# A fused encoder block: the input projection and the gates all in three f32r products, in a new order, and the expert ranks placed inside the shared expert

**Profile.** How to read it: one execution, slowest core, us unless ns; L and a number is a source line. 1 busy time by engine, 2 the same in 40 slices (tenths; PEclk the granted TensorE clock), 3 DMA queues, 4 the chain that set the end, 5 groups by cost and what they waited for, 6 DMA issues and landing times.

```text
span 1292.5 us, 16958 instructions
## 1 busy us (share of the span) xinstructions
PE 1208.6 (94%) x5546; PEld 803.2 (62%) x5546; DVE 863.3 (67%) x1274; ACT 671.6 (52%) x1049; POOL 295.8 (23%) x281
## 2 busy tenths in 40 slices
PE   6999999699999999988999999999999999999198
PEld 3444447577776468545667676666766766666076
DVE  2201039745553633759889989989899899887785
ACT  3102143144442301126788788788887887886321
POOL 1001028910000000424232232322322323222110
PEclk9899999799998999989999999999999999999589
DMA  9400112130003011926899999999999999997781
GB/s 352 176 1 0 33 40 91 33 131 1 1 2 130 1 58 66 389 96 254 312 390 378 376 389 385 389 378 380 382 391 384 386 375 379 386 372 278 301 341 49
DMA packets 54508, 299.06 MB, mean 231 GB/s; under 512 B 10277, under 2 KB 19257, under 8 KB 35898
## 3 DMA queue, kind: packets, MB, share of 16 engines
q1 hardware_dynamic: 38210, 261.67, 52.5%
q0 software_dynamic: 14336, 33.58, 7.7%
q10 hardware_dynamic: 1912, 3.15, 0.7%
HBM read 283.68 MB, written 31.46 MB: 244 GB/s over the span
## 4 chain that ended last, share of the span: by engine, by line
PE 86%; DVE 6%; POOL 3%; ACT 2%; issue 2%; DMA 1%; SPq 0%; ACTq 0%; DVEq 0%; POOLq 0%
PE bank L1767 13%; PE bank L1740 8%; PE bank L1741 8%; PE bank L1742 8%; PE bank L1470 6%; PE bank L1626 4%; PE bank L1744 4%; PE bank L1837 4%; PE bank L1597 3%; PE bank L1650 3%; PE bank L1724 3%; PE bank L1506 2%; PE bank L1676 2%; PE bank L1567 2%; PE bank L1572 2%; PE bank L1584 2%
## 5 line engine op out<-in xcount | busy, mean ns | idle before, releaser
L1301 DVE TENSOR_TENSOR gu_lo<-arena,gu_hi 128x2048 fp32r<-128x2048 f32 (+1 forms) x128 | 258.6, 2021 | 55.7 <-ACT gu_hi L846 55.7
L846 ACT ACTIVATE gu_hi<-arena 128x1024 fp32r<-128x1024 f32 (+1 forms) x192 | 226.4, 1203 | 23.4 <-PE bank L1676 13.1
L630 POOL DMA_INDIRECT y_rows<-arena,idx x64 | 112.2, 1753 | 417.4 <-ACT arena L877 410.3
L1740 PE MATMUL bank<-gu_hi,xT_hi 128*96 128x512 f32 x448 | 181.2, 404 | 4.4 <-DVE xT_lo L1293 4.4
L1741 PE MATMUL bank<-gu_lo,xT_hi 128*96 128x512 f32 x448 | 178.6, 399 | 0.0
L1742 PE MATMUL bank<-gu_hi,xT_lo 128*96 128x512 f32 x448 | 178.0, 397 | 0.0
L1307 DVE TENSOR_TENSOR w_lo<-arena,w_hi 128x2048 fp32r<-128x2048 f32 x64 | 146.3, 2286 | 2.8 <-ACT w_hi L853 2.8
L853 ACT ACTIVATE w_hi<-arena 128x2048 fp32r<-128x2048 f32 x64 | 122.2, 1909 | 0.0
L526 POOL TENSOR_SCALAR rtmp<-ssum 128x1 f32<-128x1 f32 x20 | 7.6, 380 | 408.5 <-ACT arena L820 250.5
L1740 PEld LDWEIGHTS bank<-gu_hi,xT_hi 128*96 128x96 f32 x448 | 73.4, 164 | 32.5 <-issue 4.5
L1742 PEld LDWEIGHTS bank<-gu_hi,xT_lo 128*96 128x96 f32 x448 | 73.1, 163 | 31.5
(11 more groups left out here) (302 smaller groups left out, 2070.6 us busy)
## 6 DMA issues: line engine op xcount, KB each, us to landing
arena<-in_w_exp_gu SPq DMA_DIRECT2D x64, 2048.0 KB, 13.1
arena<-in_w_exp_down SPq DMA_DIRECT2D x64, 1024.0 KB, 7.9
arena<-y_rows SPq DMA_DIRECT2D x16, 1024.0 KB, 7.0
arena<-in_w_in SPq DMA_DIRECT2D x8, 1024.0 KB, 5.3
arena<-in_w_in SPq DMA_DIRECT2D x8, 720.0 KB, 20.1
arena<-in_w_out SPq DMA_DIRECT2D x1, 4096.0 KB, 12.9
arena<-in_w_ple_gate SPq DMA_DIRECT2D x1, 4096.0 KB, 14.9
arena<-in_x SPq DMA_DIRECT2D x4, 512.0 KB, 11.3
```

The source lines that it names most:

```text
L630: pool.indirect_dma_start(y_rows, bass.IndirectOffsetOnAxis(idx[:, i.s8, 1:2], 0), y_sb[0:SLOTS, i.s2], None, bounds_check=last_y, oob_is_ ...
L846: act.activation(gu_hi[h][:, k0 - base:k1 - base], w_gu[i.s4][:, k0:k1], ACT.Copy).then_inc(a_guhi, 1)
L1301: dve.tensor_tensor(gu_lo[i.s4][piece], w_gu[i.s4][:, k0:k1], gu_hi[piece].bitcast(f32), ALU.subtract).then_inc(v_gulo, 1)
L1740: mm(out_gu, xT_hi[:, k], upper, start=k == 0, stop=False)
```

**Starting point.**

- median of 3 runs: 1298.98 us (1298.63 to 1311.44)
- the profiled execution: 1294.32 us, span 1292.5 us
- TensorE matmul busy, share of the span: 1208.6 us, 94%
- VectorE / ScalarE / GpSimd busy: 863.3 / 671.6 / 295.8 us
- granted TensorE clock, mean: 0.972
- chain that ended last: TensorE 86%, VectorE 6%, GpSimd 3%
- projection starts / head transposes start: 35.84 us / 265.55 us
- shared up product starts / first expert matmul: 524.16 us / 574.02 us
- DMA in 40 equal slices, GB/s, six slices of 32.3 us, from 485 us on: 66, 389, 96, 254, 312, 390

**Task.**

```python
def token_mixers(x, ...):
    h = rmsnorm(x, g_mix)
    z = h @ w_in                      # 512x1024 @ 1024x3488
    c_q, c_kv, k_r, q_s, k_s, v_s, a_mla, a_swa = jnp.split(
        z, [OFF_CQ, OFF_CKV, OFF_KR, OFF_QS, OFF_KS, OFF_VS, OFF_GA], axis=-1)   # 384,256,32,512,128,128,1024,1024
    q_m = (rmsnorm(c_q, g_cq) @ w_uq).reshape(B, S, MLA_HEADS, MLA_QK)
    kv_m = (rmsnorm(c_kv, g_ckv) @ w_ukv).reshape(B, S, MLA_HEADS, MLA_NOPE + MLA_V)
    ...                               # head norms and rotary embeddings on q_m, k_m (96 wide) and q_w, k_w (64 wide)
    gate_m = jax.nn.sigmoid(a_mla + b_gate[:D_MODEL])
    gate_w = jax.nn.sigmoid(a_swa + b_gate[D_MODEL:])
    merged = gate_m * (o_m @ w_br_mla) + gate_w * (o_w @ w_br_swa)
    return x + merged @ w_out

def moe_ffn(x, ...):
    h = rmsnorm(x, g_moe)
    scores = jax.nn.sigmoid(h @ w_router)            # group-limited top 8 of 64 experts
    ...
    routed = sum over the chosen experts of (silu(h @ g_e) * (h @ u_e) * weight) @ down_e   # hidden width 256
    sg, su = jnp.split(h @ w_sh_gu, 2, axis=-1)
    shared = (jax.nn.silu(sg) * su) @ w_sh_down
    return x + routed + shared
```

**Modification.** The projection, and all sixteen gates, are made in three f32r products. The weights of the projection come in three column chunks of two halves; ScalarE and VectorE split each half (`w1_upper`, `w1_lower`), and the transposed rows are split while they leave the banks (`rows_upper`, `rows_lower`), so that the whole `hT` in f32 is gone. The projection goes chunk by chunk: the chunks with the latent columns first, the last chunk amid the latent transposes and up projections, and the gates after all of that. The lower rows take the place of `x_sb`, which is loaded again after the gates. Head norms are in two parts: the latent heads (`latent_scales`, `head_norms`, `latent_rope`) and the window heads (`window_scales`, `window_norms`, `window_rope`), each with its own place among the gates. In the expert part the rank matmuls stand after the second of four blocks of the shared up product, the token weights are computed later, the first expert's index work and splits are interleaved with the shared down product, and the gate-up weights of an expert are requested one step ahead.

```diff
-        h_hi = [split(f"h_hi{i}", 39808 + 2048 * i, 4, T) for i in range(2)]
-        h_lo = [split(name, at, n, T) for name, at, n in (("h_lo0", 43904, 3), ("h_lo1", 45440, 2), ("h_lo2", 6656, 3))]
+        h_hi = split("h_hi", 4096, KD, T)
+        h_lo = split("h_lo", 0, NT, KD, P)
+        W1_AT, W1_HI_AT, W1_HALF = (20096, 23936, 35968), (13952, 31872, 13952), KD // 2 * Z_CHUNK
+        w1_hi = [[split(f"w1_hi{c}_{h}", W1_HI_AT[c] + W1_HALF * h, KD // 2, Z_CHUNK) for h in range(2)] for c in range(3)]
+        w1_lo = [[split(f"w1_lo{c}_{h}", W1_AT[c] + W1_HALF * h, KD // 2, Z_CHUNK) for h in range(2)] for c in range(3)]
...
-            for k in range(KD):
-                sp.dma_start(w1[:, k], w_in[0, tsl(k), 0:C_GATE]).then_inc(d_w1[k // 2], 16)
+            for c in range(3):
+                for h in range(2):
+                    sp.dma_start(w1[c][:, 4 * h:4 * h + 4], w_in[0, h * T:(h + 1) * T, c * Z_CHUNK:(c + 1) * Z_CHUNK]
+                                 .rearrange("(k p) d -> p k d", p=P)).then_inc(d_w1[2 * c + h], 16)
...
+                else:
+                    sp.wait_ge(pe_z, 3 * NT)
...
+            sp.wait_ge(pe_g, 2 * KD)
+            for t in range(NT):
+                sp.dma_start(x_sb[:, t], x[0, tsl(t)]).then_inc(d_x[t], 16)
...
+            sp.wait_ge(pe_gu, 1)
+            load_gu(item(0, RING))
+
             def step(i):
-                sp.wait_ge(pe_gu, i.n - i.lag4 + 1)
-                load_gu(i)
+                ahead = shift(i, 1)
+                if ahead is not None:
+                    sp.wait_ge(pe_gu, ahead.n - ahead.lag4 + 1)
+                    load_gu(ahead)
                 sp.wait_ge(pe_dn, i.n - i.lag4 + 1)
                 load_dn(i)
-            item_loop(sp, step, RING, E)
+            item_loop(sp, step, RING, E - GROUP)
+            for n in range(E - GROUP, E):
+                step(item(0, n))
...
+            def latent_scales(t):
                 pool.wait_ge(v_red, t + 1)
-                link(rms(rq[:, 0:16], sums[:, 0:16], QK, rtmp[:, 0:16]))
-                rms(rq[:, 16:26], sums[:, 16:26], HD, rtmp[:, 16:26]).then_inc(p_rsq, 1)
-                pool.wait_ge(p_rsq, t + 1)
-
-            head_scales(0)
-            for t in range(NT):
-                if t + 1 < NT:
-                    head_scales(t + 1)
+                if t:
+                    pool.wait_ge(p_rsq, t)
+                rms(rsq[:, t, 0:16], ssq[:, t, 0:16], QK, rtmp[:, 0:16]).then_inc(p_rsq, 1)
...
+            def window_scales(t):
+                pool.wait_ge(v_red, NT + t + 1)
+                pool.wait_ge(p_rsq, NT + t)
+                rms(rsq[:, t, 16:26], ssq[:, t, 16:26], HD, rtmp[:, 16:26]).then_inc(p_rsq, 1)
...
+            def latent_rope(t):
                 pool.wait_ge(v_nrm, t + 1)
                 if t:
                     pool.wait_ge(p_prep, t)
                 qh = q_sb[:, t].rearrange("p (h d) -> p h d", d=QK)
+                rotate(t, qh[:, :, NOPE:QK], MH, F_M, 0).then_inc(p_prep, 1)
+
+            def window_rope(t):
+                pool.wait_ge(v_nrm, NT + t + 1)
+                pool.wait_ge(p_prep, NT + t)
...
+                link(rotate(t, wh, WH + WKV, F_S, F_M))
                 kd = k_dup[:, t].rearrange("p (g c d) -> p g c d", c=2, d=HD)
                 pool.tensor_copy(kd[:, :, 0], wh[:, WH:])
                 pool.tensor_copy(kd[:, :, 1], wh[:, WH:]).then_inc(p_prep, 1)
 
-            pool.wait_ge(p_prep, NT)
+            latent_scales(0)
+            latent_scales(1)
+            for t in range(NT):
+                latent_rope(t)
+                if t + 2 < NT:
+                    latent_scales(t + 2)
+            for t in range(NT):
+                window_scales(t)
+                if t:
+                    window_rope(t - 1)
+            window_rope(NT - 1)
+
+            pool.wait_ge(p_prep, 2 * NT)
...
-            for t in range(NT):
+            def pp_out(t):
                 act.wait_ge(pe_pp, t + 1)
                 act.activation(pp_st[:, t, 0:BANK], bank[2 * (t % 2)][:], ACT.Copy).then_inc(a_pp, 1)
                 act.wait_ge(a_pp, t + 1)
                 act.wait_ge(v_pp, t + 1)
                 act.dma_start(pp_rows[tsl(t)], pp_st[:, t]).then_inc(d_pps, 16)
-            for t in range(NT):
-                act.wait_ge(pe_hT, 2 * t + 1)
-                act.activation(hT[:, 0:4, tsl(t)], bank[4 + 2 * (t % 2)][:].rearrange("p (c q) -> p c q", q=P),
-                               ACT.Copy).then_inc(a_hT, 1)
+
+            def rows_upper(t):
+                for j in range(2):
+                    act.wait_ge(pe_hT, 2 * t + j + 1)
+                    act.activation(h_hi[:, 4 * j:4 * j + 4, tsl(t)], bank[4 + 2 * (t % 2) + j][:].rearrange("p (c q) -> p c q", q=P),
+                                   ACT.Copy).then_inc(a_hT, 1)
+
+            def w1_upper(c, h):
+                act.wait_ge(d_w1[2 * c + h], 16)
+                if c == 1:
+                    act.wait_ge(pe_pp, NT)
+                if c == 2:
+                    act.wait_ge(pe_z, NT)
+                act.activation(w1_hi[c][h], w1[c][:, 4 * h:4 * h + 4], ACT.Copy).then_inc(a_w1, 1)
+
+            pp_out(0); rows_upper(0); pp_out(1); rows_upper(1); w1_upper(0, 0); pp_out(2); rows_upper(2)
+            w1_upper(0, 1); pp_out(3); rows_upper(3)
...
+            w1_upper(1, 0); w1_upper(1, 1)
+
+            def z_out(c, t):
+                act.wait_ge(pe_z, NT * c + t + 1)
+                act.activation(z[:, t, c * Z_CHUNK:(c + 1) * Z_CHUNK], bank[Z_BANKS[c][t]][:, 0:Z_CHUNK], ACT.Copy).then_inc(a_z, 1)
+
+            def latent_squares(t):
+                act.wait_ge((a_z, v_z)[t % 2], 3 + t // 2)
...
+                act.activation(sq[:, 1280:1312], z[:, t, C_KR:C_QS], ACT.Square).then_inc(a_sq, 1)
+
+            def window_squares(t):
+                act.wait_ge((a_z, v_z)[t % 2], 5 + t // 2)
+                if t:
+                    act.wait_ge(v_red, NT + t)
+                act.activation(sq[:, 1312:1952], z[:, t, C_QS:C_VS], ACT.Square).then_inc(a_sq, 1)
+
+            def gate_upper(c):
+
+                g = c // 2
+                act.wait_ge(d_wg[g % 2], 16 * (g // 2 + 1))
+                if c >= 2:
+                    act.wait_ge(pe_g, c - 1)
+                act.activation(wg_hi[c % 2], w_g[g % 2][:, :, (c % 2) * P:(c % 2 + 1) * P], ACT.Copy).then_inc(a_half, 1)
+
+            z_out(0, 0); z_out(0, 2); w1_upper(2, 0); w1_upper(2, 1)
+            z_out(1, 0); latent_squares(0); z_out(1, 2)
+            latent_squares(1); latent_squares(2); latent_squares(3)
+            z_out(2, 0); cT_out(0); cT_out(1)
             act.wait_ge(v_cols, 1)
             act.wait_ge(d_pps, 16 * NT)
-            gate_out(0)
-            cT_out(3)
-            for t in range(NT):
-                up_out(t)
-                gate_out(t + 1) if t < 3 else None
-
...
-            squares(0)
-            act.wait_ge(pe_up, NT)
-            act.wait_ge(v_hT, NT)
-            for i in range(2):
-                act.activation(h_hi[i], hT[:, 4 * i:4 * i + 4], ACT.Copy).then_inc(a_half, 1)
-            squares(1)
-            gate_upper(6); gate_out(4)
-            squares(2)
-            gate_upper(7); gate_out(5)
-            for c in range(SPLIT_GATE, 2 * KD):
+            up_out(0); cT_out(2); z_out(2, 2); cT_out(3); squares(0); up_out(1); squares(1); up_out(2)
+            gate_upper(0); gate_upper(1); squares(2); up_out(3); squares(3)
+            for c in range(2 * KD):
                 gate_out(c)
                 if c + 2 < 2 * KD:
                     gate_upper(c + 2)
-                if c == SPLIT_GATE + 1:
-                    squares(3)
+                if 1 <= c < NT + 1:
+                    window_squares(c - 1)
 
             for j in range(0, 22, 2):
...
-            for t in range(NT):
+            def pp_out(t):
                 dve.wait_ge(pe_pp, t + 1)
                 dve.tensor_copy(pp_st[:, t, BANK:D], bank[2 * (t % 2) + 1][:]).then_inc(v_pp, 1)
-            hT_tile(0); xn_tile(2); hT_tile(1); xn_tile(3); hT_tile(2); hT_tile(3)
...
+            def rows_lower(t):
+                dve.wait_ge(v_xn, t + 1)
+                dve.wait_ge(a_ss, t + 1)
+                for j in range(2):
+                    dve.wait_ge(a_hT, 2 * t + j + 1)
+                    dve.tensor_tensor(h_lo[:, t, 4 * j:4 * j + 4], bank[4 + 2 * (t % 2) + j][:].rearrange("p (c q) -> p c q", q=P),
+                                      h_hi[:, 4 * j:4 * j + 4, tsl(t)].bitcast(f32), ALU.subtract).then_inc(v_hT, 1)
+
+            def w1_lower(c, h):
+                dve.wait_ge(a_w1, 2 * c + h + 1)
+                dve.wait_ge(d_w1[2 * c + h], 16)
+                dve.tensor_tensor(w1_lo[c][h], w1[c][:, 4 * h:4 * h + 4], w1_hi[c][h].bitcast(f32), ALU.subtract).then_inc(v_w1, 1)
+
+            xn_tile(0); xn_tile(1); pp_out(0); rows_lower(0); xn_tile(2); pp_out(1); rows_lower(1); xn_tile(3)
+            w1_lower(0, 0); pp_out(2); rows_lower(2); w1_lower(0, 1); pp_out(3); rows_lower(3)
...
```

(252 more changed lines are left out.)

122 lines of the change are left out of this document (44 added, 78 removed).

**Effect.** Change in run time: -3.4%.

| | before | after |
|---|---|---|
| median of four runs each, us | 1298.81 | 1257.50 (1256.88 to 1259.04) |
| ratio, 95% interval | | 0.9664 (0.9613 to 0.9715) |
| the profiled execution: time, span, us | 1294.32, 1292.5 | 1259.04, 1257.1 |
| granted TensorE clock, mean | 0.972 | 0.974 |
| projection starts, us | 35.8 | 35.8 |

The two profiled executions differ by 35.4 us: 29.0 us arise between the start of the projection and the head transposes, 3.9 us between there and the first expert matmul (4.0 us of them behind the start of the shared up product), and 2.5 us from there to the gate-up matmul of the 64th expert; from that to the end both take 101.6 us. The medians differ by more, 41.3 us; the experiments bear on where the rest is. Ratios are formed from fast runs alone and are not the quotient of the medians.

What follows compares the result with a forecast made beforehand. TensorE was taken to bound the stage from projection to head transposes: 52 us at best, less 17 us given back, leaves 35 us. With 6 us in the expert part, 1299 - 35 - 6 = 1258 us, range 1240 to 1277.

Steps and rivals of the forecast that it cites:

- That TensorE bounds the stage: From the projection's start at 35.8 us to the head transposes at 265.5 us, TensorE is busy almost throughout and sets the time.
- The 19 us for the projection: Projection: 80.2 us as plain f32 becomes 61 us as 288 f32r matmuls of about 0.213 us, 19 us less.
- a little: First projection tile: TensorE was expected to wait slightly there; no separate size was given.
- The 24 us for gates 6 to 15: Gates 6 to 15: 65.0 us busy plus 13.7 us waiting becomes 55 us without waits, 24 us less.
- The 9 us for gates 0 to 5: Gates 0 to 5: 42.1 us becomes 33 us as 144 f32r matmuls, 9 us less.
- The give-back of 17 us: Projection to head transposes: 17 us of gain lost, with TensorE waits expected at third up tile, gates 2 and 3.
- should end just before the last gate: Norm work on GpSimd and VectorE, begun under the up products, is spread and finishes just ahead of the final gate.
- The stage as a whole: Projection start to head transposes: 35 us of gain was expected to stay.
- the best case: Projection and all gates together: 52 us less at best, before any losses to waits.
- The front of the expert part, 6 us: Expert part: first expert's weight splits, 3.87 us, move under the shared down product; other reordering may add 2 us.
- earlier ranks and requests: Expert part: making ranks and requesting weights sooner may add 2 us of gain.
- That the later experts only shift: Expert loop: later experts keep the DMA rings nearly full and merely move in time; no gain was counted.

**Why the time fell to 1257.5 us, and where the prediction was right and wrong.**

The change made the kernel 41.3 us faster in the medians (1298.8 to 1257.5 us). The main cause is that the input projection and the first six gates are made of three f32r matmuls each instead of one plain f32 matmul, in a stage that TensorE bounds: about 22 of the 29.0 us by which the stretch from the start of the projection to the head transposes became shorter (35.8 to 265.4 us before, 35.8 to 236.4 us after). With the same new order but the projection as plain f32, the kernel took 1272.2 us and the head transposes started 13.0 us later. With all sixteen gates plain as well it took 1286.8 us, and the head transposes started at 265.4 us, just where they started before. Its gates took 6.87 us each without any wait, against 5.44 us for an undisturbed gate in three products; so the form is worth 1.43 us a gate, 8.6 us for the six that were plain before (the other ten had three products before too). The remaining 7 us of the stage are TensorE's waits and the slow matmuls behind them, which fell from about 23 to 17.6 us, and a slower start of the projection in the profiled execution before, some 2.4 us. That start varies: two kernels that are alike up to there took 58.2 and 59.9 us for their first 72 plain matmuls. Beyond the stage, the front of the expert part gave about 6 us. What is left, 6 to 8 us, shows only in the medians and most likely comes from the earlier request of the gate-up weights; for the kernel before itself that is not shown.

1. **That TensorE bounds the stage, and that the product form pays: right.** TensorE stayed almost wholly busy, and the longer matmuls of the projection put back came out in the time, 14.7 us.

2. **The 19 us for the projection: too large.** It was forecast from 0.213 us for each of 288 matmuls. Once running they took 0.218 us, and TensorE came to them from an idle stretch of 4.0 us ahead of the first projection tile, which had been forecast only as "a little": in 30 to 40 us the granted clock was 0.83, and the first eight matmuls took about 0.40 us each, the level of 1.2 GHz, against 0.22 us at 2.4 GHz. Over the first 216 the mean was 0.226 us. From 79.9 us the projection went to 64.6 us, 15.3 us less; putting the plain form back cost 13.0 us in the stage.

3. **The 24 us for gates 6 to 15: too large, because busy times were added that overlap.** Their rows before the change sum to 65.0 us busy and 13.7 us of waits, 78.7 us. On the wall these gates took 74.0 us (191.5 to 265.5 us), since each of their thirty products of eight matmuls is recorded with 1.98 us while the next one starts 1.81 us after it. Undisturbed they take 54.4 us, so 19.6 us could be gained and not 24. The 9 us for gates 0 to 5 were right: 41.5 us before, 32.6 us at the new pace.

4. **The give-back of 17 us: right in kind and in its first place, wrong in the second.** The forecast was that VectorE's program order would make TensorE wait for the copy of the third up tile and for the lower parts of gates 2 and 3. The first wait came, 5.6 us. Gates 2 and 3 were fed in time. Instead gates 7 and 8 waited, 5.8 us in all, because their lower parts stood behind window norms that waited up to 4.5 us for scales from GpSimd, and GpSimd makes a scale only after the rotation ahead of it. The step that failed is the one that looked at GpSimd's sum of work ("should end just before the last gate") and not at the order in which VectorE waits for its pieces. GpSimd did end early, at 203 us. The 17 us were not added up from waits, so that they fit the measured sum, 16.7 us, is luck.

5. **What a long wait costs is more than the wait.** The up product behind the first one took 6.11 us instead of 3.87 us, and the eight matmuls behind the second took 3.78 us instead of 1.81 us, the eight after those 2.96 us; the clock granted in 190 to 200 us was 0.66. The two waits with their slow matmuls make 5.6 + 2.2 + 5.8 + 3.1 = 16.7 us. With only VectorE's order altered, so that the copy of the third up tile and the lower parts of gates 5 and 7 to 10 come ahead of norms that wait for GpSimd, the kernel took 1246.4 us, 11.1 us less, two waits of 2.9 and 1.3 us were left, and the clock in 190 to 200 us was 1.00. So most of this cost was order, not load: GpSimd was as busy there, 9.71 of 10 us. The Trainium skill, page "TensorE: Matmul & The Clock Gate", section "What's actually happening", says that a clock gate halves the array's clock to 1.2 GHz when it has been idle; the traces here agree, with 0.40 us after a wait and 0.22 us in the flow.

6. **The stage as a whole: 29 us, not 35.** Read from starts of matmuls, the best case was 15.3 us for the projection, 8.9 us for gates 0 to 5 and 19.6 us for the others, 43.8 us instead of 52. Another 3.2 us came from waits and slow matmuls among the first gates and up products, which the forecast had left out. The give-back was 16.7 us and about 0.9 us of smaller pieces. That leaves 29.4 us, where 29.0 us were measured.

7. **The front of the expert part, 6 us: right in size, half of it for another reason.** The first expert matmul came 46.0 instead of 50.0 us after the start of the shared up product, since the first expert's splits no longer stand alone on the chain; this is the part that was forecast. The rest had been put down to earlier ranks and requests. The trace shows it at the first expert: before, TensorE had waited 4.4 us ahead of it, the granted clock was 0.50 for the next 6 us, and 7.6 us passed to the last part of its gate-up product. After, there was no such wait, the clock was 1.00 and it was 4.9 us; 2.5 us of gain were left some experts on. With ranks, splits and token weights put back, and the early request of weights kept, the kernel took 1263.4 us, 5.9 us more.

8. **That the later experts only shift, their weight transfers nearly filling the rings: wrong, and it hid in the total.** With only the request of the gate-up weights put back to its old place, the kernel took 1268.5 us, 11 us more, with runs from 1258.3 to 1272.0 us. In its profile the gate-up weights took a median of 20.8 us to land instead of 8.3 us, ScalarE waited 34.7 us in all for them, and the loop over the experts took 623.6 us instead of 614.4 us. The old request came only after a wait for a down product, together with the request of the down weights; the new one comes as soon as the gate-up product has let go of its slot. The page "DMA: Bandwidth & Descriptors" of the Trainium skill, section "Queues, rings and completion order", says that each DMA engine takes the descriptors of a ring in their order; the landing times agree with that, though no run here separated this from other reasons for a late landing. The one profile of the kernel before has the old request too, and yet a loop of 616.9 us, a median landing of 13.1 us and no wait of ScalarE for these transfers; it was read as typical. Its execution took 1294.3 us, where the medians of that kernel were 1298.8 to 1301.1 us and single runs went up to 1311.7 us. That its slower executions had the same late transfers is likely, but none of them was profiled, and it does not explain the whole spread: one run took 1285.6 us, less than the profiled one.

The forecast of 1258 us was therefore met by two errors that cancel: the first stage gave 6 us less than forecast, and 41.3 - 29.0 - 5.9 = 6.4 us came from elsewhere, most likely from the early request of weights, forecast at next to nothing. That the total came out within 1 us is luck. What the request is worth alone stays loose: 6.8 us between the medians of two kernels with the old front (1270.2 and 1263.4 us), 11 us between two with the new one (1268.5 and 1257.5 us), measured in separate sessions and with a spread of 7 to 14 us where the request is late, 2 to 6 us where it is early.

**What to carry to other kernels.**

Where TensorE bounds a stage of f32 products, splitting both factors and making three f32r matmuls is worth 0.18 us in 0.86 us for 512 columns, if the splits fit beneath. When work is laid beneath such a stream, compare not only each engine's sum but what stands behind each wait in its program order: copies out of banks and splits that TensorE needs should come ahead of anything that waits for a third engine. Price a stretch by the starts of its matmuls and not by the sum of their busy times, which overlap. In a ring of weights, request each buffer right behind the product that frees it, not behind a later one, and compare the profiled execution with the spread of the runs before calling such a loop indifferent.

**What was not expected of the hardware.**

The loop over the experts kept the DMA share at 1.0 in both requests' profiles. It took 614 to 617 us with the early request and 624 to 627 us with the late one in the changed kernel's variants, while the profiled execution of the kernel before took 617 us with the late one. In the middle, 900 to 1000 and 1000 to 1100 us, the rates were 379 and 383 GB/s in the changed kernel and 376 and 368 GB/s with the expert part put back. A DMA share of 1.0 in a window therefore does not say that the engines behind it are fed in time; the time from issue to landing told the two apart, 8.3 us against 18.7 us, with 13.1 us in the profile of the kernel before, where nobody waited.
